# Key selection on VectorE: weigh and move two row blocks with one instruction each

**Trace summary.** One profiled execution on the slowest core, in us unless ns is written; L12 is line 12 of the kernel. 1 busy time (PEld: TensorE's weight loads), 2 busy tenths in 40 slices (PEclk: granted clock), 3 DMA queues, 4 the chain that ended last, 5 costly groups with the idle time before them and its releaser, 6 DMA issues. The chain is left out here.

```text
span 2942.2 us, 41240 instructions
## 1 busy us (share of the span) xinstructions
PE 2625.1 (89%) x13904; PEld 2066.5 (70%) x13904; DVE 2019.2 (69%) x4296; ACT 1560.4 (53%) x3019; POOL 1164.5 (40%) x987
## 2 busy tenths in 40 slices
PE   6999798999999997989998988996898888996887
PEld 5878665677878785657776776775677675775666
DVE  4473497888446627868965459996767449997766
ACT  4222376787432216758944237665845227675851
POOL 0100287564101006855611006973822004982831
PEclk9999999999999999999999999997989899997999
DMA  4443210101334411000042101110032201110022
GB/s 130 124 154 102 84 40 15 44 1 66 106 106 137 130 55 52 29 22 30 1 143 72 51 19 37 45 43 15 1 141 74 61 22 30 44 40 26 1 94 86
DMA packets 84606, 181.93 MB, mean 62 GB/s; under 512 B 12552, under 2 KB 19720, under 8 KB 84360
## 3 DMA queue, kind: packets, MB, share of 16 engines
q1 hardware_dynamic: 67980, 150.69, 15.8%
q10 hardware_dynamic: 16416, 28.61, 3.2%
HBM read 149.87 MB, written 33.33 MB: 62 GB/s over the span
## 5 line engine op out<-in xcount | busy, mean ns | idle before, releaser
L1417 POOL TENSOR_SCALAR a_prob<-a_prob,a_ratio 128x1024 f32<-128x1024 f32 x64 | 71.9, 1124 | 442.0 <-DVE a_ratio L1375 442.0
L2351 DVE TENSOR_SCALAR_CACHE_REDUCE select_rows<-masks,select_cuts 128x1024 bf16<-128x1024 int16 (+7 forms) x264 | 229.6, 873 | 0.2
L1858 PE MATMUL ps<-o_w_hi,hh 128*128 128x512 f32 x512 | 210.9, 412 | 9.4 <-DVE o_w_lo L1778 9.4
L1858 PE MATMUL ps<-o_w_hi,hl 128*128 128x512 f32 x512 | 207.0, 404 | 0.0
L1858 PE MATMUL ps<-o_w_lo,hh 128*128 128x512 f32 x512 | 206.2, 403 | 0.0
L1834 POOL TENSOR_TENSOR o_rstd<-o_rstd,nhalf 128x1 f32<-128x1 f32 x56 | 46.7, 834 | 387.0 <-DVE o_rstd L1715 228.4
L1097 POOL TENSOR_SCALAR b_prob<-b_prob,a_guest_small 128x1024 f32<-128x1024 f32 x128 | 144.1, 1125 | 128.1 <-DVE a_guest_small L1041 125.4
L1364 DVE CUSTOM_DVE_ANT_0 a_prob<-ps,a_bias 128x1024 f32<-128x1024 f32 x128 | 151.8, 1221 | 50.8 <-PE ps L1490 32.9
L1033 DVE CUSTOM_DVE_ANT_1 b_prob<-ps,a_guest_small 128x1024 f32<-128x1024 f32 x128 | 156.0, 1219 | 31.3 <-PE ps L1174 31.3
L1016 DVE TENSOR_TENSOR a_attn_t_lo<-ps,a_attn_t_hi 128x512 fp32r<-128x512 f32 x256 | 163.7, 680 | 14.2 <-ACT a_attn_t_hi L963 13.7
L2526 PE MATMUL ps<-hh,w_hi 128*128 128x512 f32 x384 | 153.2, 399 | 11.8 <-POOL w_lo L2489 7.2
(11 more groups left out here) (393 smaller groups left out, 8060.8 us busy)
## 6 DMA issues: line engine op xcount, KB each, us to landing
w_early<-in_w_in SPq DMA_DIRECT2D x108, 256.0 KB, 2.8
ada_w<-in_w_ada ACTq DMA_DIRECT2D x96, 256.0 KB, 2.7
w_raw<-in_w_in SPq DMA_DIRECT2D x78, 256.0 KB, 2.7
ak<-gates SPq DMA_DIRECT2D x32, 256.0 KB, 2.9
xcur<-aq SPq DMA_DIRECT2D x16, 512.0 KB, 4.5
y<-xcur SPq DMA_DIRECT2D x16, 512.0 KB, 3.7
a_bias<-bias_tiles SPq DMA_DIRECT2D x8, 960.0 KB, 4.9
bq<-in_w_out SPq DMA_DIRECT2D x12, 512.0 KB, 3.5
```

What stands on the lines that cost most here:

```text
L1858: mm = nc.tensor.matmul(o, lhs, rhs, start=(k == 0 and i == 0), stop=(k == K - 1 and i == 2))
L2351: spare_free[z] = mark(nc.vector.tensor_scalar(spare[:, z, 0:(qb + 1) * P], values, against, None, op, ALU.add, accum_out=column(count_of, ...
```

**Starting point.**

| what | value |
|---|---|
| median of three runs | 2940.61 us (2939.41 to 2947.4) |
| profiled execution, its own time | 2943.89 us |
| span in the profile | 2942.2 us |
| busy share PE / DVE / ACT / POOL | 89% / 69% / 53% / 40% |
| counts on DVE (L2351) | 264, 229.6 us in all |
| weighs (L2372), first sparse layer | 128, mean 155 ns |
| moves (L2377), first sparse layer | 128, mean 210 ns |
| busy DVE / PE in 1910 to 1930 us | 20.00 / 20.00 us of 20 |
| last write of masks by DVE, first sparse layer (L2436) | starts 1996.64, lasts 0.62 us |
| first heads instruction on ACT (L977) | starts 1997.56, after an idle time that PE's queue ended |

**Reference program.**

```python
def sparse_attention(q, k, v, q_idx, k_idx, w_idx):
    top = min(TOPK_MAX, s // 4)                      # 256 of 1024 keys
    def block(i):                                    # 128 queries at a time
        logits = jnp.einsum('bthd,bsd->bths', qib, k_idx) * (IDX_DIM ** -0.5)
        score = jnp.einsum('bth,bths->bts', wb, jax.nn.relu(logits)).astype(jnp.float32)
        score = jnp.where(causal[None], score, -jnp.inf)
        _, idx = lax.top_k(score, top)
        ...
    # softmax over the kept keys, then the values

# in the layer around it:
proj = h @ w_in                                      # q, k, v, gates, index queries and keys
y_a = silu(z_a) * spatial_gating_unit(u, v, ...)
y_b = silu(z_b) * sparse_attention(q, k, val, q_idx, k_idx, w_idx)
```

**Change tried.** The four blocks of DVE form two pairs, columns 0 and 1 (blocks 7 and 3) and columns 2 and 3 (blocks 4 and 2). One weigh and one move, each over two columns, settle a pair. The move is now a `scalar_tensor_tensor` with a constant instead of a `tensor_scalar` with the cut as a per-row scalar operand. The order in a bit is: count 7, weigh pair 1 of the bit before, count 3, move pair 1, count 4, weigh pair 0, count 2, move pair 0. Each count waits for the move of its pair, and the first count of a pair comes directly behind that move.

```diff
-                def weigh(qb, bit):
-                    after(counted_at[qb])
-                    settled[qb] = mark(nc.vector.tensor_scalar(column(kept, qb), column(count_of, qb), TOPK - 0.5,
-                                                               float(1 << bit), ALU.is_ge, ALU.mult))
-
-                def move(qb, bit):
-                    after(settled[qb])
-                    settled[qb] = mark(nc.vector.tensor_scalar(column(cut, qb), column(kept, qb), -0.5 * (1 << bit),
-                                                               column(cut, qb), ALU.add, ALU.add))
+                def weigh(pair, bit):
+                    after(counted_at[pair])
+                    two = slice(2 * pair, 2 * pair + 2)
+                    weighed_at[pair] = mark(nc.vector.tensor_scalar(kept[:, two], count_of[:, two], TOPK - 0.5,
+                                                                    float(1 << bit), ALU.is_ge, ALU.mult))
+
+                def move(pair, bit):
+                    after(weighed_at[pair])
+                    two = slice(2 * pair, 2 * pair + 2)
+                    settled[pair] = mark(nc.vector.scalar_tensor_tensor(cut[:, two], kept[:, two], -0.5 * (1 << bit),
+                                                                        cut[:, two], ALU.add, ALU.add))
...
                     for bit in range(BITS - 1, -1, -1):
                         for i, qb in enumerate(BY_DVE):
-                            after(settled[qb])
-                            counted_at[qb] = count(qb, column(cut, qb), scores(qb) if half else upper(qb), ALU.is_ge)
-                            if i >= 1 or bit < BITS - 1:
-                                weigh(BY_DVE[i - 1], bit if i >= 1 else bit + 1)
-                            if i >= 2 or bit < BITS - 1:
-                                move(BY_DVE[i - 2], bit if i >= 2 else bit + 1)
-                    weigh(BY_DVE[3], 0)
-                    move(BY_DVE[2], 0)
-                    move(BY_DVE[3], 0)
-                    after(settled[BY_DVE[3]])
+                            after(settled[i // 2])
+                            counted_at[i // 2] = count(qb, column(cut, qb), scores(qb) if half else upper(qb), ALU.is_ge)
+                            if i == 0 and bit < BITS - 1:
+                                weigh(1, bit + 1)
+                            elif i == 1 and bit < BITS - 1:
+                                move(1, bit + 1)
+                            elif i == 2:
+                                weigh(0, bit)
+                            elif i == 3:
+                                move(0, bit)
+                    weigh(1, 0)
+                    move(1, 0)
+                    after(settled[1])
```

More of the change, by code:

```diff
@@ L2397, in _ @@
                     last = mark(nc.vector.memset(cut[:, 0:4], HALF_RANGE / 2 - 0.5 if half else -0.5))
-                    counted_at, settled = {}, {qb: last for qb in BY_DVE}
+                    counted_at, weighed_at, settled = {}, {}, {0: last, 1: last}
                     for bit in range(BITS - 1, -1, -1):
                         for i, qb in enumerate(BY_DVE):
-                            after(settled[qb])
-                            counted_at[qb] = count(qb, column(cut, qb), scores(qb) if half else upper(qb), ALU.is_ge)
-                            if i >= 1 or bit < BITS - 1:
-                                weigh(BY_DVE[i - 1], bit if i >= 1 else bit + 1)
-                            if i >= 2 or bit < BITS - 1:
-                                move(BY_DVE[i - 2], bit if i >= 2 else bit + 1)
-                    weigh(BY_DVE[3], 0)
-                    move(BY_DVE[2], 0)
-                    move(BY_DVE[3], 0)
-                    after(settled[BY_DVE[3]])
+                            after(settled[i // 2])
[11 more added lines that the diff above has]
+                    after(settled[1])
                 for qb in BY_DVE:
```

**After the run.** Slower: a run takes 1.7% more time than it did.

The kernel became slower: 2993.68 us (2990.73 to 2995.32, 4 runs) against 2942.64 us for the kernel before, measured again beside it. The ratio is 1.0166, with a 95% interval of 1.0154 to 1.0179, which is about 49 us. The profiled spans differ by 46.7 us (2988.9 against 2942.2).

A forecast was written before the change was run, and what follows sets the result against it. VectorE was taken to end the phase, with TensorE's last banks capping the gain: about 1.7 us in the first layer and 2.4 in the second, so about 4 off 2940.6 gives 2936.6; expected 2936.8 us, range 2931 to 2942.

The forecast's parts named there:

- What bounds the stage: While the bits are found: VectorE and TensorE both full; VectorE ends the phase, its time counts until it meets TensorE.
- What the change saves: VectorE's weighs and moves: 0.76 us a bit becomes 0.60 or 0.50, a gain of 5 to 8 us a layer.
- The count behind its move: In each bit on VectorE: a count needing the move just before it starts 0.24 us behind that move's start, twice.
- the forecast's strongest way to slower: Count directly behind its move waits 0.45 us instead of 0.24: 8 us a layer, about 2957 us; slower had chance 0.04.
- the forecast's rows: Stream timings on VectorE before: weigh 0.06 us start to start, move 0.13, count 0.24 behind the move it needs.
- The cap by TensorE: At weigh_gate: TensorE's last banks limit the masks' gain to about 1.7 and 2.4 us in the two layers; TensorE keeps pace.
- the masks before weigh_gate: On VectorE before weigh_gate: they only fall elsewhere among GpSimd's work, moving that by a microsecond or so.

**Why the prediction was wrong.**

The main cause: a two-column tensor_scalar and a scalar_tensor_tensor with two tensor inputs wait on VectorE until the GpSimd instruction that is running has ended (all but GpSimd's own tensor_scalar, of which more below), and the one-column tensor_scalar instructions that they replaced do not. In the kernel before, 459 one-column instructions started while GpSimd was running, and none took more than 0.23 us. In this phase GpSimd mostly runs instructions of about 1.3 us: it was busy for over 19 of every 20 us in the upper bits of the kernel after and for 14 to 17 in the lower. The mean weigh rose from 151 to 475 ns and the mean move from 206 to 576; 32 bits took 166 us a layer instead of 126. With the work of GpSimd cut down for both kernels, the slowdown fell from 1.7% to 0.6%, and in bits that met no GpSimd instruction the new weigh and move took 0.15 to 0.17 us.

**What bounds the stage.** The forecast said that VectorE ends the phase and that a change of its time passes to the heads unless it meets TensorE. That was right. The phase became 23.5 and 22.9 us longer in the two layers, 46.4 of the 46.7 us between the profiled spans.

**What the change saves.** Forecast: 0.76 us of small instructions a bit become 0.50 to 0.60, from durations of one-column instructions. That was the step that failed: "2 x (0.06 + 0.24) = 0.60, or 0.50 if a move without the per-row scalar is ready as soon as a weigh". It put the wait for GpSimd at nothing. It took the price of a form of instruction from another form with the same number of bytes. The arithmetic held only where GpSimd was idle: there a bit took 3.73 us against 3.93, a gain of 0.20. With GpSimd at work a bit took about 5.2 us on average, 1.25 us more than before where the forecast had 0.16 to 0.26 less.

**The count behind its move.** This was the forecast's strongest way to slower, at 0.45 us each. It is real and small: with the pair order alone and the old instructions, 16 bits took 67.1 us instead of 63.1, which is 0.25 us a bit for two such places, near the 0.22 that the forecast's rows give (0.24 instead of 0.13 us, twice). That kernel took 2950.45 us, 0.18% above the kernel before. So slower was foreseen as a possibility, but at the wrong place and at a third of its size: 2957 us, where 2993.68 was measured.

**The cap by TensorE.** The forecast said that little of a gain would arrive, because weigh_gate needs TensorE's last banks. The full change never came to it: TensorE did not keep its pace, as the forecast had it, but stopped for 18.5 us for banks that ScalarE emptied late, behind VectorE, and even so weigh_gate waited for nothing. The cap was met where VectorE was early: in the kernel before with GpSimd's work cut down, weigh_gate waited 8.5 us in each layer for TensorE's bank.

**What the page before already showed.** The trace of the kernel before holds a small multi-column instruction in the middle of GpSimd's work. Timeline of VectorE before, and of GpSimd before:

```profile
1959.32 1.27 DVE L2414 TENSOR_SCALAR select_counts<-select_counts 128x4 f32<-128x4 f32 x1
1960.51 0.16 DVE L2415 TENSOR_SCALAR select_minus<-select_cuts 128x4 f32<-128x4 f32 x1
1960.70 1.52 DVE L2432 TENSOR_SCALAR select_rows<-masks,select_cuts 128x512 f32<-128x512 f32 x1
```

```profile
1959.27 1.29 POOL L2476 TENSOR_TENSOR p_tanh<-p_tanh,y 128x512 f32<-128x512 f32 x1
```

Four numbers a row took 1.27 us, and the next four 0.16. The first ends at 1960.59, GpSimd's instruction at 1960.56. This pair of rows had the price of the change in it, and the forecast did not use it. The mask instruction behind it tells the same: a tensor_scalar over 512 elements took 1.52 us there and, in the kernel after, with GpSimd idle, 0.49. Timeline of VectorE after:

```profile
1990.95 0.49 DVE L2437 TENSOR_SCALAR select_rows<-masks,select_cuts 128x512 f32<-128x512 f32 x1
```

The forecast did let the masks before weigh_gate depend on where GpSimd's work fell, and put that at a microsecond or so. From the last counts to weigh_gate it was 8.9 us (23.8 before, 14.9 after), in the kernel's favour. It did not ask the same of the small instructions.

**A rule that bears on it.** The Trainium skill, in "SBUF — State Buffer", section "Who interferes with whom", says that VectorE and GpSimd share a pair of SBUF ports as an exclusive lock, that tensor_scalar in a two-port mode takes it and that an instruction with two SBUF inputs contends with a GpSimd instruction that reads SBUF. The Trainium skill's "VectorE: DVE Perf Modes", section "Mode 2×_2P — use both read ports for one tensor", asks for that mode that the outermost dimension other than one be even, or odd and equal in source and destination; two columns have such a dimension, and one column has none. By that rule the trace agrees: 0.42 and 0.97 us for the two-column weigh beside GpSimd, 0.15 for a one-column weigh, and a wait for the two-input move even at one column. No run here shows the ports themselves.

**What to carry to other kernels.**

Fewer and wider is no gain by itself: before small per-row instructions of VectorE are merged or given a second tensor input, ask what GpSimd runs at that moment, since the merged form may last as long as whatever GpSimd has in hand. Take the price of a new form from a row of that form in that neighbourhood, not from the old form's; a tiny instruction with a duration of a microsecond is such a row. Such a wait stands in the duration and not in the idle column, so an engine at 100% busy can be one that waits.

**What the runs showed of the hardware that was not expected.**

**The two engines fall into step.** In the kernel after, bits of VectorE start at 1864.81 and 1870.35, 5.54 us apart, and GpSimd's round of rotation and low half starts at 1864.02 and 1869.55, 5.53 us apart. A wait that ends with a GpSimd instruction sets where in GpSimd's round the next one begins. This fits that the halves of the change do not add: with the two-column weigh alone the upper 16 bits took 82.2 us, with the two-column move alone 81.7, and with both 82.5. It is not a fixed round, though: with one-column moves as scalar_tensor_tensor and the old weighs the same bits took 90.1 us. Why that is, no run shows.

**Not every GpSimd instruction holds VectorE up.** Beside GpSimd's tensor_scalar with two per-row scalars, which takes some 2.1 us, the two-column instructions of the kernel after did not wait while much of it was still to come. Timeline of GpSimd after, then of VectorE after:

```profile
1821.14 2.08 POOL L2463 TENSOR_SCALAR v<-v,v_mean,v_var 128x512 f32<-128x512 f32 x1
```

```profile
1821.16 0.17 DVE L2373 TENSOR_SCALAR select_kept<-select_counts 128x2 f32<-128x2 f32 x1
...
1821.91 0.15 DVE L2379 SCALAR_TENSOR_TENSOR select_cuts<-select_kept,select_cuts 128x2 f32<-128x2 f32 x1
...
1822.90 0.34 DVE L2373 TENSOR_SCALAR select_kept<-select_counts 128x2 f32<-128x2 f32 x1
```

Two take their idle price in the middle of it, and the third ends at 1823.24, 0.02 us after GpSimd's end at 1823.22. In both layers 28 two-column instructions started inside such a tensor_scalar, and 22 of them took 0.15 to 0.17 us. The Trainium skill's "SBUF — State Buffer", section "Who interferes with whom", has the lock held for the whole instruction; here the trace does not agree for this form, and the measurement decides. Why this one differs was not tried.
